# A hybrid DeltaNet/S5 decoder block on eight cores: decay columns paired, J's product ahead of the second taps, y's rows moved by DMA, z's first tiles behind y, DVE's two-source operations as STT

## The chip, the cores and the metric

One Trainium2 chip, a program on all 8 of its NeuronCores. Each core computes its own 128 of the 1024 positions and sends nothing to another core: it gets the sequence up to its last position, padded in front, and a mask. The metric is the device time of the slowest core in microseconds, the median of several runs. Engines: TensorE (PE, matmul; PEld its weight loads), VectorE (DVE), ScalarE (ACT), GpSimd (POOL) and SyncE (SP, which here issues most DMAs).

## The reference, cut to what matters

```python
h = rmsnorm(x) * (1.0 + scale) + shift           # scale, shift, gate from c @ w_ada + b_ada
proj = h @ w_in
qkv, z_a, beta_in, a_in, u_s5, z_b, gate_a, gate_b = split(proj)
y_a = deltanet_branch(qkv, z_a, beta_in, a_in, ...)   # 8 heads: conv, chunked delta rule, gated norm
y_b = s5_branch(u_s5, z_b, ...)
merged = sigmoid(gate_a) * y_a + sigmoid(gate_b) * y_b
x = x + gate * (merged @ w_out)
return rmsnorm(x) * final_norm_w

def deltanet_branch(...):
    beta = sigmoid(beta_in)                       # 8 columns
    g = -exp(a_log) * softplus(a_in + dt_bias)    # 8 columns
    ...
def s5_branch(...):
    y = s5_scan(u, ...)                           # complex diagonal recurrence, 32 groups of 16 channels
    gy = gelu(y)
    y = gy * sigmoid(gy @ glu_w + glu_b)
    return (y * silu(z)) @ w_proj
```

All is float32. D_MODEL is 1024, the S5 width 512, SEQ 1024.

## The kernel before, in words

The program is a row of blocks; at a block's end all engines meet. The blocks are phase A (block 1: norm, the S5 branch's input projection and scan, and the decay and beta columns), block 4 (`c4`: GELU, GLU, silu gate and projection of S5), the heads (`c5`: eight DeltaNet heads) and the tail (`c7`). Each engine works off its own list in the order in which it is written, with semaphore waits written by hand.

A product of full precision is made as three passes of fp32r operands (`product3`, L168 to L172): high by high, high by low, low by high. Weights come as tiles of 512 KB (`load_w`, L142; a ring of three slots `raw` in front, other places later). ScalarE makes a tile's high half (`split_hi`), GpSimd its low half (`split_lo`, L165).

Phase A, in the order of TensorE's list (L621 to L787):
- The modulation and h's transposes; `h_lo` (L341) makes the low halves of h, six on DVE and two on GpSimd. Then the input projection of u, tiles 0 to 3, L663.
- `un`, half of it copied by ScalarE (L524), half by DVE (L925), is turned by L669. DVE comes to its copies only after the tables for the S5 powers (`table_start`, `table_double`, L832 to L851, in `tab2`), L914, the output powers of two quarters (L424 to L428), `first_weights` and the skip terms (L905). GpSimd meanwhile makes low halves and output powers of its own. DVE's chains wait after every step.
- For each of four quarters: weights, kernel taps, chunk states (L679 to L705). SP moves the taps into `dg` with 32 DMAs within SBUF (L466).
- J's first product (L726); the decay and beta columns (`decay_and_beta`, L708): 16 columns `baH`, `baL` against all of h, 48 products of 512 columns, with J's second product (L730) between the halves. DVE's state steps (L952 to L964) begin after that product.
- ScalarE copies the 16 rows (L545), TensorE turns them (L736), makes the taps of y's first two quarters (`y_taps`, L748), J's third product (L761) from DVE's `t2`, and after DVE's SS (L964) the states (`y_states`, L753).
- ScalarE copies each quarter of y out as 16 rows (L557). `y_rows` (L763) brings it to 128 rows with eight products by a selection matrix `sel` into one PSUM bank (L770). Behind the third quarter stand the four products of the decay's cumulative sums (L783 to L786).

SP's list at the end of phase A (L468 to L473): the taps' moves, tiles 4 to 6 (the z tiles 0 to 2), then a wait for `g_stored`.

Block 4: SP loads tiles 7 to 13 and the heads' first three. DVE clears `gateB` (L1090), then makes `hO`, the core's own columns of h (L1091). TensorE makes z from tiles 4, 5, 6 and 9 (`z_rows`, L1027 to L1033), with the turned GELU and the GLU product (L1048) between them. GELU (L1068 to L1098) reads y from PSUM. Then silu, gate and projection (L1060).

Of the kernel before, what the change touches and what calls it, by code (L numbers as in the profile page):

```python
# [5 lines left out]
P = 128  # L6
D = 1024
T = 1024
OWN = T // CORES
HEADS, HD = 8, 128  # L10
KT = D // P
# [83 lines left out]
def build_program(nc, a, out, g_dram):  # L95
    ctx = ExitStack()
    with ctx:
# [7 lines left out]
        cst = sb("cst", [P, NCONST, P])  # L105
        raw = sb("raw", [P, RW, D])
        wH = sb("wH", [P, RS, D], F32R)
        wL = sb("wL", [P, RS, D], F32R)
# [59 lines left out]
        def product3(pe, dst, lh, ll, rh, rl, first, last):  # L168

            pe.matmul(dst, lh, rh, start=first, stop=False)  # L170
            pe.matmul(dst, lh, rl, start=False, stop=False)  # L171
            return pe.matmul(dst, ll, rh, start=False, stop=last)  # L172

# [67 lines left out]

        def s5_angle(dve, link, n):
            tt = dve.tensor_tensor
# [17 lines left out]
        def s5_factor(dve, link, n, are, aim):  # L261
            tt = dve.tensor_tensor
# [23 lines left out]
        def s5_rotations(dve, link):  # L286
            tt = dve.tensor_tensor
# [6 lines left out]
        def s5_powers(dve, link, n, are, aim, pw):  # L294
            tt = dve.tensor_tensor
# [20 lines left out]
        with ExitStack() as c1:  # L316
# [24 lines left out]
            def h_lo(eng, k):  # L341
                eng.wait_ge(hH_done, k + 1)
                ins = eng.tensor_tensor(hL[:, k, :], xT[:, k, :], hH[:, k, :].bitcast(F32), ALU.subtract)
                ins.then_inc(hL_pool if k in HL_POOL else hL_dve, 1)
# [6 lines left out]
            sel = s1("sel", [OC, STEP * OC + STEP])  # L351
# [39 lines left out]
            baT = s5c[0:2 * HEADS, :, :, :].rearrange("p a g i -> p (a g i)")  # L391
# [13 lines left out]
            y_turned = sem("y_turned")  # L405
# [24 lines left out]
            with nc.Block() as block:  # L430
                @block.sync
                def _(sp):
# [24 lines left out]
                    sp.dma_start(sel[:, :], a["sel"]).then_inc(ba_in, 16)  # L457
# [13 lines left out]
                    for t in range(RW + 1, TILE_LATE + 1):  # L471
                        load_w(sp, t)
# [3 lines left out]
                def _(act):  # L476
# [42 lines left out]
                    act.wait_ge(ba_in, 64)  # L519
# [25 lines left out]
                    act.activation(baT, ps[0:2 * HEADS, 6:8, :].rearrange("p a b -> p (a b)"), ACT.Copy).then_inc(ba_copied, 1)  # L545
# [75 lines left out]
                def _(pe):  # L621
# [86 lines left out]
                    def decay_and_beta(i):  # L708
# [25 lines left out]
                    pe.wait_ge(ba_copied, 1)  # L734
                    for n in range(NT):
                        tr = pe.transpose(ps[:, 2, n * 16:(n + 1) * 16], baT[:, n * P:(n + 1) * P], cst[0:16, IDENT, 0:16])  # L736
                    tr.then_inc(ba_t, 1)

# [24 lines left out]
                    def y_rows(i):  # L763

                        if i == 0:
                            pe.wait_ge(J_copied, 1)
                            pe.wait_ge(ba_in, 64)
                        pe.wait_ge(yo_done, 2 * i + 2)
                        for j in range(STEP):
                            mm = pe.matmul(ps[:, YB, i * P:(i + 1) * P], sel[:, STEP - 1 - j:STEP - 1 - j + P], yo[i % NY][:, j, :, :].rearrange("c g i -> c (g i)"),  # L770
# [1439 lines left out]
```

## Time and profile before

| | |
|---|---|
| median of 3 runs | 705.61 us (704.2 to 707.49) |
| the profiled execution | 712.58 us |
| its span on the slowest core (core 4 of 8) | 710.5 us |
| spans of the eight cores | 699.5 to 710.5 us |
| busy, core 4: PE, PEld | 632.6 us (89%), 476.5 us (67%) |
| busy, core 4: DVE, ACT, POOL | 479.6 us (68%), 262.4 us (37%), 167.3 us (24%) |
| DMA | 67.41 MB, mean 95 GB/s |

The span is the time from a core's first to its last instruction; the execution's own time is taken outside and is some 2 us longer. Busy time is the time in which an engine executes; a matmul's end is modelled, so neighbours overlap in the rows. The product of two float32 operands (not fp32r) shows as two instructions, so eight in a row are four products. The granted clock is a share of full speed. A row of the timeline gives start, time, engine, line, operation, output and inputs, count, and in brackets the idle time before it with what ended it.

### The profile page before, as it was taken

To read this page: it belongs to the slowest core of one execution; us is meant where nothing else is said; L and a number is where in the kernel's file an instruction comes from. 1 tells how busy PE (TensorE), PEld (TensorE's weight loads), DVE (VectorE), ACT (ScalarE), POOL (GpSimd) and SP (SyncE) were. 2 spreads that over 40 slices of the span, in tenths; PEclk is the share of its full clock that TensorE was granted. 3 is DMA by queue.
4 is the path that set the end of the run, shared out by engine and by line. 5 is a ranking of instruction groups with operands and counts; after the bars stand their busy time and mean duration, and the time that the engine had idled before them with its cause. 6 is when DMAs were issued, how large, how long until landed. Compare 5 with 4: busy or idle time off the path is not lost. (4 is left out here: it accounts for less than half of the span.)

```text
span 710.5 us, 9913 instructions; the slowest of 8 cores (699.5 to 710.5 us)
## 1 busy us (share of the span) xinstructions
PE 632.6 (89%) x3482; PEld 476.5 (67%) x3482; DVE 479.6 (68%) x1303; ACT 262.4 (37%) x644; POOL 167.3 (24%) x130
## 2 busy tenths in 40 slices
PE   2849699599898899999999999999999999999974
PEld 2433599586485377877877887878778877575531
DVE  2689899847302225688888878888888788875132
ACT  3535410132031244644355345453563444322110
POOL 1023394473000113402213124032221211101000
PEclk9977688678886899999999999999999999999998
DMA  8846100013205383501203105021030030447573
GB/s 270 260 154 199 43 1 0 1 18 51 89 3 177 104 231 129 147 32 56 93 2 99 51 1 129 21 79 71 1 90 1 7 112 3 154 166 228 197 204 122
DMA packets 22787, 67.41 MB, mean 95 GB/s; under 512 B 7361, under 2 KB 7697, under 8 KB 21714
## 3 DMA queue, kind: packets, MB, share of 16 engines
q1 hardware_dynamic: 21216, 63.05, 29.2%
q10 hardware_dynamic: 1522, 3.72, 1.7%
q8 instruction: 28, 0.46, 0.3%
q14 instruction: 21, 0.17, 0.1%
HBM read 65.03 MB, written 0.56 MB: 92 GB/s over the span
## 5 line engine op out<-in xcount | busy, mean ns | idle before, releaser
L170 PE MATMUL ps<-hH,wH 128*128 128x512 f32 (+1 forms) x320 | 132.0, 412 | 1.6 <-PEq L1015 1.4
L172 PE MATMUL ps<-hH,wL 128*128 128x512 f32 (+1 forms) x320 | 118.5, 370 | 0.0
L171 PE MATMUL ps<-hL,wH 128*128 128x512 f32 (+1 forms) x320 | 118.1, 369 | 0.0
L165 POOL TENSOR_TENSOR wL<-raw,wH 128x1024 fp32r<-128x1024 f32 x27 | 65.5, 2429 | 176.3 <-ACT wH L160 176.3
L170 PEld LDWEIGHTS ps<-hH,wH 128*128 128x128 f32 x320 | 60.8, 190 | 10.9 <-issue 4.9
L172 PEld LDWEIGHTS ps<-hH,wL 128*128 128x128 f32 x320 | 60.3, 189 | 10.8
L1580 ACT ACTIVATE xs<-ps,cols 128x128 f32<-128x128 f32 x56 | 20.6, 367 | 118.1 <-PE ps L1433 118.0
L171 PEld LDWEIGHTS ps<-hL,wH 128*128 128x128 f32 x320 | 60.9, 190 | 4.3
L1758 DVE SCALAR_TENSOR_TENSOR kc<-cin_k,cw,kc 128x1024 f32<-128x1024 f32 x24 | 30.8, 1282 | 13.0 <-ACT kc L1513 12.4
L1706 POOL TENSOR_TENSOR dec<-dec,cst 128x128 f32<-128x128 f32 x8 | 3.6, 455 | 141.4 <-ACT dec L1558 141.4
L638 PE MATMUL ps<-wada,p 128*128 128x512 f32 x64 | 34.1, 691 | 2.2 <-DMA wada<-in_wada_dram 2.1
L1394 PE MATMUL ps<-R,X 64*64 64x64 f32 (+1 forms) x384 | 33.4, 238 | 2.3 <-ACT R L1587 2.3
L1394 PEld LDWEIGHTS ps<-R,X 64*64 64x64 f32 (+1 forms) x384 | 31.1, 154 | 5.3 <-ACT R L1587 3.9
L170 PE MATMUL ps<-wH,hH 128*128 128x512 f32 x64 | 28.6, 448 | 6.5 <-DVE p L801 6.5
L627 PE MATMUL ps<-cst,xr 128*128 128x128 f32 x64 | 12.7, 368 | 23.9 <-DVE xr L795 23.9
L160 ACT ACTIVATE wH<-raw 128x1024 fp32r<-128x1024 f32 x28 | 29.6, 1060 | 9.7 <-DMA eye<-in_eye_dram 5.6
L1241 PE MATMUL ps<-raw,hO 128*128 128x512 f32 x60 | 31.0, 607 | 0.2
L1758 DVE SCALAR_TENSOR_TENSOR vc<-cin_v,cw,vc 128x1024 f32<-128x1024 f32 x24 | 30.7, 1278 | 0.3
L1827 DVE TENSOR_TENSOR ps<-ps,R 128x8 f32<-128x8 f32 (+14 forms) x120 | 28.0, 233 | 4.1
L1829 DVE TENSOR_TENSOR R<-R,ps 128x8 f32<-128x8 f32 (+14 forms) x120 | 26.6, 222 | 4.1
L1433 PEld LDWEIGHTS ps<-rb,Y 128*128 128x128 f32 x112 | 19.2, 188 | 14.8 <-DVE rb L1881 6.8
L1881 DVE SCALAR_TENSOR_TENSOR rb<-ps,csc,vb 128x128 f32<-128x128 f32 x56 | 19.5, 349 | 14.2 <-PE ps L1415 14.0
(410 smaller groups left out, 1399.0 us busy)
## 6 DMA issues: line engine op xcount, KB each, us to landing
raw<-in_w_dram SPq DMA_DIRECT2D x63, 512.0 KB, 4.6
wada<-in_wada_dram SPq DMA_DIRECT2D x8, 1024.0 KB, 6.6
rg<-g_scratch SPq DMA_DIRECT2D x8, 512.0 KB, 7.2
gtan<-in_wgate_dram SPq DMA_DIRECT2D x8, 512.0 KB, 4.2
xr<-in_x_dram ACTq DMA_DIRECT2D x5, 512.0 KB, 8.5
kc<-in_w_dram SPq DMA_DIRECT2D x4, 512.0 KB, 8.5
xr<-in_x_dram SPq DMA_DIRECT2D x3, 512.0 KB, 6.7
Y<-in_w_dram SPq DMA_DIRECT2D x2, 512.0 KB, 9.5
```

What stands on the lines that cost most here:

```text
L160: act.activation(w_parts(t)[0], raw_of(t), ACT.Copy).then_inc(w_hi, 1)
L165: ins = eng.tensor_tensor(lo, raw_of(t), hi.bitcast(F32), ALU.subtract)
L170: pe.matmul(dst, lh, rh, start=first, stop=False)
L171: pe.matmul(dst, lh, rl, start=False, stop=False)
L172: return pe.matmul(dst, ll, rh, start=False, stop=last)
L638: mm = pe.matmul(ps[:, 4 + f % 2, :], cB[:, r * KT // 2 + k, :], wada[:, u % RA, k, :], start=(r == 0 and k == 0), stop=(r == 1 and k == K ...
L1241: mm = pe.matmul(acc_bank(name), hO[:, k, :], raw_of(t)[:, u % 2 * CW:(u % 2 + 1) * CW], start=(k == 0), stop=(k == KT - 1))
L1394: mm = pe.matmul(lev_y(g)[0:r, n, :], X[0:r, GT * g + n, 0:r], R[0:r, GT * g + n, :], start=True, stop=True)
L1580: act.activation(xs[:, :], AP, ACT.Copy, scale=col(h, C_ES, n)).then_inc(S["xs_done"], 1)
L1758: dve.scalar_tensor_tensor(acc[:, :], src[:, o + tap:o + tap + w], cw[:, h, SOFF[s] + tap:SOFF[s] + tap + 1], acc[:, :], ALU.mult, ALU.add ...
L1827: tt(row16(w), row16(w), N16[:, :, i:w].to_broadcast([P, NT, w]), ALU.mult).then_inc(S["sub_done"], 1)
L1829: tt(X16[:, :, 0:w], X16[:, :, 0:w], row16(w), ALU.add).then_inc(S["sub_done"], 1)
```

## The change

- Phase A's decay: `baH` and `baL` lie side by side as `baP`, 32 columns. One pass of h's high half gives rows 0 to 15 (high) and 16 to 31 (low); a second pass with `baH` and h's low half adds to rows 0 to 15. DVE sums the two sets after the turn.
- `tab2` and `baP` lie in tile 2's slot of the ring. So DVE waits for tile 2's low half before `table_start`, ScalarE before `baH`, and SP loads tile 5 into the slot only after state step 2 and the decay products.
- J's third product stands after the first quarter's taps and the turned columns, ahead of the second quarter's taps.
- `y_rows`, `sel` and its load go. SP moves each quarter of y from its 16 rows to the 128 rows of `y4`, which lies in `wH`'s place; GELU reads `y4` in SBUF.
- `hO` lies in place from the start; DVE makes it ahead of its wait for J's second product. `z_rows` of tiles 4, 5 and 6 stand at the end of phase A.
- In block 4 ScalarE begins with GELU's square; DVE clears `gateB` after GELU, and the row's load is issued after GELU's turn.
- DVE's `tensor_tensor` in phase A becomes `scalar_tensor_tensor` with a factor of 1.0, but for operations with four dimensions and a few others.
- The tail uses semaphores of the heads again; `in7`, `sq7_done` and `out_stored` go.

```diff
+        raw_at = nc.sbuf_base
         raw = sb("raw", [P, RW, D])
+        hO = sb("hO", [P, KT, OWN])
+        y_at = nc.sbuf_base
         wH = sb("wH", [P, RS, D], F32R)
+        y4 = nc.alloc_sbuf_tensor_at("y4", [P, S5W], F32, offset=y_at)
...
+        def two_sources(dve):
+            return lambda out, x, y, op: dve.scalar_tensor_tensor(out, x, 1.0, y, ALU.mult, op)
...
-            tt = dve.tensor_tensor
+            tt = two_sources(dve)
...
-            tab2 = s1("tab2", [P, 2, GROUPS, STEP])
+            tab2 = raw[:, 2, 0:2 * GROUPS * STEP].rearrange("p (a g k) -> p a g k", a=2, g=GROUPS)
-            baH = s1("baH", [P, KT, 2 * HEADS], F32R)
-            baL = s1("baL", [P, KT, 2 * HEADS], F32R)
+            baP = nc.alloc_sbuf_tensor_at("baP", [P, KT, 4 * HEADS], F32R, offset=raw_at + (2 * D + 2 * GROUPS * STEP) * 4)
+            baH, baL = (baP[:, :, n * 2 * HEADS:(n + 1) * 2 * HEADS] for n in range(2))
...
-                    sp.dma_start(sel[:, :], a["sel"]).then_inc(ba_in, 16)
...
-                    for t in range(RW + 1, TILE_LATE + 1):
-                        load_w(sp, t)
+                    load_w(sp, RW + 1)
+                    load_w(sp, TILE_LATE)
+                    sp.wait_ge(state, 2)
+                    sp.wait_ge(ba_full, 1)
+                    load_w(sp, RW + 2)
+                    for i in range(CT):
+                        sp.wait_ge(yo_done, 2 * i + 2)
+                        sp.dma_start(y4[:, i * P:(i + 1) * P],
+                                     yo[i % NY].rearrange("c j g i -> c j (g i)")).then_inc(y_moved[i % NY], 16)
                     sp.wait_ge(g_stored, 16)
...
+                    wait_lo(act, TILE_U + 2)
                     act.activation(baH[:, :, :], baW, ACT.Copy).then_inc(baH_done, 1)
...
-                            act.wait_ge(y_turned, i - NY + 1)
+                            act.wait_ge(y_moved[i % NY], 16 * (i // NY))
...
-                                mm = product3(pe, ps[0:2 * HEADS, 6 + n, :], baH[:, k, :], baL[:, k, :], hH[:, k, n * HALF:(n + 1) * HALF],
-                                              hL[:, k, n * HALF:(n + 1) * HALF], k == 0, k == KT - 1)
+                                cols_, rows2, rows1 = slice(n * HALF, (n + 1) * HALF), ps[0:4 * HEADS, 6 + n, :], ps[0:2 * HEADS, 6 + n, :]
+                                if k < KT - 1:
+                                    pe.matmul(rows2, baP[:, k, :], hH[:, k, cols_], start=(k == 0), stop=False)
+                                mm = pe.matmul(rows1, baH[:, k, :], hL[:, k, cols_], start=False, stop=False)
+                                if k == KT - 1:
+                                    mm = pe.matmul(rows2, baP[:, k, :], hH[:, k, cols_], start=False, stop=True)
...
-                    for i in range(NY):
-                        y_taps(i)
+                    y_taps(0)
+                    pe.wait_ge(ba_copied, 1)
+                    for n in range(NT):
+                        tr = pe.transpose(ps[:, 2, n * 4 * HEADS:(n + 1) * 4 * HEADS], baT[:, n * P:(n + 1) * P], cst[0:4 * HEADS, IDENT, 0:4 * HEADS])
+                    tr.then_inc(ba_t, 1)
                     pe.wait_ge(state, 9)
                     pe.matmul(ps[:, 3, :], cst[:, JSWAP, :], flat(t2), start=True, stop=True).then_inc(J_full, 1)
+                    y_taps(1)
...
-                        if i:
-                            y_rows(i - 1)
...
-                    y_rows(CT - 1)
+                    pe.wait_ge(own_ready, 1)
+                    for n in range(3):
+                        z_rows(pe, n)
...
+                    wait_lo(dve, TILE_U + 2)
                     table_start(ct2, st2)
...
+                    dve.tensor_tensor(hO[:, :, :], hH[:, :, T - OWN:T].bitcast(F32), hL[:, :, T - OWN:T].bitcast(F32), ALU.add).then_inc(own_ready, 1)
                     dve.wait_ge(J_full, 2)
...
-                    dve.tensor_copy(ba.rearrange("p n c -> p (n c)"), ps[:, 2, 0:2 * HEADS * NT]).then_inc(ba_nat, 1)
+                    dve.tensor_reduce(ba, ps[:, 2, 0:4 * HEADS * NT].rearrange("p (n a c) -> p n c a", n=NT, a=2), AX, ALU.add).then_inc(ba_nat, 1)
...
-                    pe.wait_ge(own_ready, 1)
-                    z_rows(0)
-                    z_rows(1)
                     pe.wait_ge(gelu_dve, 3)
                     for k in range(CT):
                         tr = pe.transpose(ps[:, 6, k * P:(k + 1) * P], gy[:, k * P:(k + 1) * P], ident)
                     tr.then_inc(turned, 1)
-                    z_rows(2)
...
+                    for n in range(NY):
+                        act.wait_ge(y_moved[n], 16 * CT // NY)
+                    act.activation(th4[:, :], y4[:, :], ACT.Square).then_inc(gelu_act, 1)
                     act.dma_start(cG[:, :], a["cT"]).then_inc(gate_in, 16)
-                    act.wait_ge(gate_zero, 1)
-                    act.dma_start(gateB[0:1, :], a["bgate"]).then_inc(gate_in, 16)
-                    act.activation(th4[:, :], yp, ACT.Square).then_inc(gelu_act, 1)
```

## Rows read from the trace of the kernel before

**Rows 1.** Cores: span and mean granted clock of two of the eight.
```profile
core 0: 699.5 us, clock 0.965
...
core 4: 710.5 us, clock 0.926
```

**Rows 2.** Core 4 by stage: stretch, length, five engines busy, PEclk, DMA share, GB/s.
```profile
187.90:218.60 30.70, 29.78 (x205) 24.10 (x203) 2.85 (x13) 8.01 (x15) 0.00 (x0) 0.80 0.01 2
218.60:250.20 31.60, 24.80 (x49) 10.54 (x49) 9.35 (x10) 6.56 (x9) 2.41 (x2) 0.75 0.52 158
250.20:680.00 429.80, 415.05 (x2599) 325.56 (x2599) 322.23 (x1032) 184.51 (x512) 89.95 (x74) 1.00 0.29 87
```

**Rows 3.** Timeline of TensorE, core 4: the turn of `un`.
```profile
139.31 6.73 PE L669 MATMUL ps<-cst,xT 128*128 128x128 f32 x32 [7.81 <-DVE xT L925]
```

**Rows 4.** Timeline of DVE, core 4, beside GpSimd's work.
```profile
84.56 2.48 DVE L878 SCALAR_TENSOR_TENSOR xT<-mask,modT,xT 128x1024 f32<-128x1024 f32 x1 [0.97 <-ACT xT L507]
...
93.01 2.00 DVE L836 COPY tab<-q 128x32 f32<-128x32 f32 x1
...
99.64 0.19 DVE L828 TENSOR_TENSOR q<-q 128x32 f32<-128x32 f32 x1
99.87 1.92 DVE L829 SCALAR_TENSOR_TENSOR q<-q 128x32 f32<-128x32 f32 x1
```

**Rows 5.** Timeline of GpSimd, core 4, the same stretch.
```profile
83.56 2.39 POOL L343 TENSOR_TENSOR hL<-xT,hH 128x1024 fp32r<-128x1024 f32 x1 [8.54 <-ACT hH L510]
...
91.59 5.72 POOL L165 TENSOR_TENSOR wL<-raw,wH 128x1024 fp32r<-128x1024 f32 x2
...
99.64 2.10 POOL L425 TENSOR_TENSOR wada<-s5c,cb 128x1024 f32<-128x1024 f32 x1
```

**Rows 6.** Timeline of TensorE, core 4: decay, J, taps, states, y's rows.
```profile
180.03 0.43 PE L171 MATMUL ps<-hL,baH 128*16 128x512 f32 x1
...
185.81 0.43 PE L172 MATMUL ps<-hH,baL 128*16 128x512 f32 x1
187.35 0.71 PE L736 MATMUL ps<-cst,s5c 16*128 16x16 f32 x8 [1.10 <-ACT s5c L545]
187.99 4.37 PE L748 MATMUL ps<-xT 128*16 128x128 f32 x32
192.29 1.34 PE L761 MATMUL ps<-wada,cst 128*128 128x512 f32 x2
194.48 4.38 PE L753 MATMUL ps<-p,wada 128*16 128x128 f32 x32 [0.85 <-DVE wada L964]
198.79 2.42 PE L770 MATMUL ps<-s5b,sel 16*128 16x128 f32 x16
...
215.71 2.82 PE L770 MATMUL ps<-s5c,sel 16*128 16x128 f32 x16
```

**Rows 7.** Timeline of DVE, core 4: its waits for J's second and third product.
```profile
180.05 0.39 DVE L952 TENSOR_TENSOR wada<-tab,ps 128x224 f32<-128x224 f32 x1 [4.29 <-PE ps L730]
...
193.74 0.69 DVE L964 TENSOR_TENSOR wada<-wada,ps 128x512 f32<-128x512 f32 x1 [8.42 <-PE ps L761]
```

**Rows 8.** Line L466, core 4: the taps' moves within SBUF, issue to landing.
```profile
DMA to landing us min/median/max: 1.8/2.1/2.8
```

**Rows 9.** DMA issues of core 4 from 218 to 262 us: count, size, median to landing.
```profile
raw<-in_w_dram SPq DMA_DIRECT2D x12, 512.0 KB, 5.5
...
eye<-in_eye_dram SPq DMA_DIRECT2D x1, 8.0 KB, 5.0
```

**Rows 10.** Timeline of TensorE, core 4, in block 4.
```profile
221.15 6.72 PE L1032 MATMUL ps<-raw,hO 128*128 128x512 f32 x8 [2.62 <-DVE hO L1091]
...
229.87 3.60 PE L1048 MATMUL ps<-raw,gT 128*128 128x512 f32 x8
```

**Rows 11.** Timeline of all engines, core 4: GELU's first and last operation.
```profile
220.59 0.60 ACT L1068 ACTIVATE th<-ps 128x512 f32<-128x512 f32 x1 [5.95 <-DVE gateB L1090]
...
223.32 0.69 DVE L1098 SCALAR_TENSOR_TENSOR gy<-th,ps 128x512 f32<-128x512 f32 x1 [0.70 <-ACT th L1070]
```

More of the change, by code:

```diff
@@ L172, in product3, with z_rows @@
             return pe.matmul(dst, ll, rh, start=False, stop=last)
+        def z_rows(pe, n):
+            t = TILES_ZB[n]
+            wait_landed(pe, t)
+            for kk in range(2):
+                k = 2 * n + kk
+                mm = pe.matmul(ps[:, 0, :], hO[:, k, :], raw_of(t)[:, kk * CW:(kk + 1) * CW], start=(k == 0), stop=(k == KT - 1))
+            mm.then_inc(w_used, 1)
         gstack = ExitStack()
@@ L261, in s5_factor @@
         def s5_factor(dve, link, n, are, aim):
-            tt = dve.tensor_tensor
+            tt = two_sources(dve)
             dve.wait_ge(par_act, 4)
@@ L286, in s5_rotations @@
         def s5_rotations(dve, link):
-            tt = dve.tensor_tensor
+            tt = two_sources(dve)
             for _r in range(3):
@@ L294, in s5_powers @@
         def s5_powers(dve, link, n, are, aim, pw):
-            tt = dve.tensor_tensor
+            tt = two_sources(dve)
             for m in (1, 2, 4):
@@ L342, in h_lo @@
                 eng.wait_ge(hH_done, k + 1)
-                ins = eng.tensor_tensor(hL[:, k, :], xT[:, k, :], hH[:, k, :].bitcast(F32), ALU.subtract)
-                ins.then_inc(hL_pool if k in HL_POOL else hL_dve, 1)
+                if k in HL_POOL:
+                    eng.tensor_tensor(hL[:, k, :], xT[:, k, :], hH[:, k, :].bitcast(F32), ALU.subtract).then_inc(hL_pool, 1)
+                else:
+                    two_sources(eng)(hL[:, k, :], xT[:, k, :], hH[:, k, :].bitcast(F32), ALU.subtract).then_inc(hL_dve, 1)
             p1 = s1("p1", [P, GROUPS, STEP + 1, GI])
@@ L404, in build_program @@
             dg_in = [sem(f"dg_in{n}") for n in range(NK)]
-            y_turned = sem("y_turned")
+            y_moved = [sem(f"y_moved{n}") for n in range(NY)]
             g8 = lambda i: slice(i * CG, (i + 1) * CG)
@@ L757, in _ @@
                     pe.wait_ge(ksb_done, 2 * CT)
-                    for i in range(NY):
-                        y_taps(i)
+                    y_taps(0)
[3 more added lines that the diff above has]
+                    tr.then_inc(ba_t, 1)
                     pe.wait_ge(state, 9)
                     pe.matmul(ps[:, 3, :], cst[:, JSWAP, :], flat(t2), start=True, stop=True).then_inc(J_full, 1)
+                    y_taps(1)
                     pe.wait_ge(state, 10)
[L763 to L770, printed above, removed]
-                                           start=(j == 0), stop=(j == STEP - 1))
-                        mm.then_inc(y_turned, 1)
                     for i in range(CT):
@@ L817, in _ @@
                     link = s5_links(dve, n_par)
-                    tt = dve.tensor_tensor
+                    tt = two_sources(dve)
                     m = [0]
@@ L894, in first_weights @@
                     def first_weights():
-                        tt(v4(dgw), Bb(0, 0), Av(ua, 0), ALU.mult).then_inc(w_ready, 1)
-                        tt(v4(tmp), Bb(1, 0), Av(va, 0), ALU.mult).then_inc(w_ready, 1)
+                        dve.tensor_tensor(v4(dgw), Bb(0, 0), Av(ua, 0), ALU.mult).then_inc(w_ready, 1)
+                        dve.tensor_tensor(v4(tmp), Bb(1, 0), Av(va, 0), ALU.mult).then_inc(w_ready, 1)
                         dve.wait_ge(w_ready, 2)
-                        tt(v4(dgw), v4(dgw), v4(tmp), ALU.add).then_inc(w_ready, 1)
+                        dve.tensor_tensor(v4(dgw), v4(dgw), v4(tmp), ALU.add).then_inc(w_ready, 1)
                         dve.wait_ge(w_ready, 3)
@@ L1026, in _ @@
                 def _(pe):
-                    def z_rows(n):
-                        t = TILES_ZB[n]
-                        wait_landed(pe, t)
-                        for kk in range(2):
-                            k = 2 * n + kk
-                            mm = pe.matmul(ps[:, 0, :], hO[:, k, :], raw_of(t)[:, kk * CW:(kk + 1) * CW], start=(k == 0), stop=(k == KT - 1))
-                        mm.then_inc(w_used, 1)
-                    pe.wait_ge(own_ready, 1)
-                    z_rows(0)
-                    z_rows(1)
                     pe.wait_ge(gelu_dve, 3)
@@ L1101, in _ @@
                     dve.wait_ge(gate_in, 48)
-                    dve.scalar_tensor_tensor(y4[:, :], ps[:, 2, :], 0.5, glub[:, :], ALU.mult, ALU.add).then_inc(pre_glu, 1)
+                    dve.scalar_tensor_tensor(glu_in[:, :], ps[:, 2, :], 0.5, glub[:, :], ALU.mult, ALU.add).then_inc(pre_glu, 1)
                     dve.wait_ge(glu_act, 1)
@@ L2034, in _ @@
                     sp.wait_ge(Z["res_dve"], 4)
-                    sp.dma_start(out, sq[:, :]).then_inc(Z["out_stored"], 16)
-                    sp.wait_ge(Z["out_stored"], 16)
+                    sp.dma_start(out, sq[:, :]).then_inc(g_stored, 16)
+                    sp.wait_ge(g_stored, 32)
                 @block.tensor
@@ L2079, in _ @@
                     act.wait_ge(Z["res_dve"], 2)
-                    act.activation(sq[:, :], yb[:, :], ACT.Square, accum_out=ss7[:, :]).then_inc(Z["sq7_done"], 1)
+                    act.activation(sq[:, :], yb[:, :], ACT.Square, accum_out=ss7[:, :]).then_inc(Z["so_done"], 1)
                 @block.gpsimd
```

57 lines of the change are left out of this document (25 added, 32 removed).

## The prediction

> **What bounds the kernel now.** I read four views, in this order. First the cores: the slowest, core 4, takes 710.5 us at a mean granted clock of 0.926, core 0 takes 699.5 at 0.965 [rows 1]; the cores differ by the clock that TensorE got ahead of the heads, not by their work. Then the span of core 4 by stage: the heads, 250.2 to 680, run at 1.00 with TensorE busy 415 of 430 us, and nothing in the change touches them. The two stretches in front, 187.9 to 218.6 and 218.6 to 250.2, are at 0.80 and 0.75 [rows 2]. So whatever makes the heads begin earlier comes off the total one for one, and I only have to follow TensorE from about 130 us to the heads' start at 250.2. Third, TensorE in order of time: it has work nearly throughout, and its waits name the next limit: 7.81 us for DVE's copies of `un` [rows 3], the waits round J's third product, and the start of block 4. The execution shown took 712.58 us beside its span of 710.5; the median of the runs is 705.61. The sum is made against 712.58 and then carried to the median.
>
> **The change part by part**, on core 4.
>
> *STT for tensor_tensor on DVE.* I take 0. The hope could only be that DVE no longer waits for GpSimd. The trace already holds STTs with two SBUF sources beside a GpSimd operation: L829 took 1.92 us at 99.87 while GpSimd's L425 ran from 99.64 to 101.74, and L828, same shape, 0.19 in the gap just before; the 1024-column L878 took 2.48 at 84.56 while GpSimd's L343 ran from 83.56 to 85.95 [rows 4, 5]. Both end just after the GpSimd operation does, as tensor_tensor does. Alone the forms cost nearly the same, so bounds are a few tenths either way; the case that STT escapes is a rival.
>
> *tab2 and the paired baP in tile 2's place.* DVE's second tables now wait until tile 2's low half is made; so does ScalarE's baH, and GpSimd's baL behind it, but GpSimd gets to that only behind both its output powers, so there it is covered. GpSimd makes the low halves of tiles 2 and 3 from 91.59, 5.72 for the two [rows 5], so tile 2's is done by about 95, and DVE's tables start there. Up to then DVE now does two memsets and waits 2.00 us for GpSimd with its first copy [rows 4]. Queued behind the wait is all of DVE's chain up to the `un` copies, for which TensorE waits [rows 3], so any delay is paid. One to three small operations less get through between GpSimd's; at about 0.2 each, as L828, I take +0.5. Bounds: 0, and +2.1, one GpSimd operation such as L425 [rows 5], if DVE misses a whole gap. The Trainium skill ("SBUF — State Buffer", Who interferes with whom) says that the pair of ports is an exclusive lock and that whoever issues second blocks fully; taken strictly, this step would cost +2.1 and the sum below would be -11.8 instead of -13.4. The trace agrees on the lock, but L828 shows a second operation slipping through [rows 4].
>
> *Paired decay columns.* 48 products of 512 columns become 32: the low columns ride as further rows of the same pass. From 180.03 to 185.81 lie 22 starts, 0.263 each [rows 6]. Sixteen fewer: **-4.2**. Half of it lies ahead of J's second product, for which DVE sat idle 4.29 us [rows 7], half behind it; both are on the path. The sum of the rows of ba becomes a reduce of 256 elements instead of a copy of 128, some 0.1, which only beta's columns see.
>
> *J ahead of the second taps.* Now from the last decay product's end, 186.24, TensorE waits for ScalarE's copy (1.10), turns ba, makes both taps (4.37) and only then J (192.29); DVE's SS at 193.74 releases the states at 194.48: 8.2 us [rows 6, 7]. After: taps 0 (2.2, covering the wait for the copy), transposes 0.65, J about 0.9, taps 1 (2.2, covering SS), 5.9 in all; t2 would be done by then, since DVE starts earlier by the first half of the decay's saving. **-2.3.** hO's sum (1.2 us of DVE) moves into DVE's wait for J [rows 7]; if that wait shrank below it, it would cost up to 1.2.
>
> *y's rows by DMA.* The four groups of selection products go: 2.42 at 198.79, 2.82 at 215.71, two of the same size between [rows 6], 10.1 busy, some 0.3 of it overlap: **-9.8**. In their place SP issues four copies of 64 KB. Such copies within SBUF (the taps' moves) landed 1.8 to 2.8 us after issue [rows 8]. The last starts when y's last tile is copied out, about 1.1 us after the last states, and lands some 3.5 us after them; the z products cover it. SP's copies stand behind tile 5's load, which waits for state 2 and for the decay products; both come before the first y. If a copy took as long as a tile's load in a full queue (5.5) [rows 9], 0.7 would show. One load, `sel`, is gone. Tile 5 is loaded later than now, but still well before its use, over 10 us by these sums.
>
> *z's first tiles behind y.* Six products, 12 passes, move from block 4 into the end of this one. At full clock a pass is 3.60/8 = 0.45 [rows 10]: 5.4; at 0.81 6.7; I take **+6.0**. Their cold start goes with the move: TensorE now follows the states without a pause.
>
> *Start of block 4.* Now: 218.53, when the last selection product ends, to 229.87, the first GLU product: 11.3 us [rows 6, 10]. In it DVE clears gateB and makes hO first, then come eight z passes at mostly the low clock (6.72) while gelu is long done at 224.01 [rows 10, 11]. After: about 0.3 for the block's change, then gelu, 3.4 us from Square to its last product [rows 11], transposes and their copy 1.4 (as L736's 0.71 and Square's 0.60 [rows 6, 11]): 5.1, against tiles that land 5.5 after issue in the median [rows 9], the block's first ones, GLU's, at the front of the queue. **-6.2.** gateB's clearing and its load come behind gelu; the load has 3 to 6 us before DVE's GLU sum waits for it, and 8 KB landed after 5.0 in a busy queue [rows 9], so 0 to +1.5; I take +0.2.
>
> *The low clock moves on to GLU.* After a pause of 2.62 us TensorE's first eight passes took 6.72, against 3.60 for eight behind them [rows 10]: most of the first eight at the lower of its two levels, 1.2 GHz, the others at 2.4. After the change the pause is longer, about 4 us, and GLU's eight passes stand behind it: +3.1 at most, 0 if the clock holds; I take **+2.4**. The semaphores reused in the tail add no instruction: 0.
>
> **Sum:** 0.5 - 4.2 - 2.3 - 9.8 + 6.0 - 6.2 + 0.2 + 2.4 = **-13.4** on core 4: 712.58 to 699.2. A core that got the full clock saves less, since the products removed are shorter there: the TensorE terms (-4.2 - 9.8 + 6.0 = -8.0) times 0.81 make -6.5, the sum -11.9. The other runs, 7 us under the one profiled, lie between the two kinds, so I take -12.6: **693.0 us**.
>
> **Rivals.** *STT does escape GpSimd.* Then DVE's tables no longer crawl beside GpSimd, and TensorE's wait of 7.81 [rows 3] shrinks to some 2.5 that four copies of Square's length take: 5.3 more, and more yet on a core with a faster TensorE: about 687. Against it: the two STTs that waited. *A transfer takes the place of the work removed:* y's last copy, gateB's row or GLU's tiles land late, as the busy queue's 5.5 and 5.0 against 2.1 allow [rows 8, 9]; with DVE a whole GpSimd operation late besides (1.6 over the 0.5) 4 to 6 us of the gain go: about 698. *Nothing arrives at the end:* the heads could wait for loads that don't come earlier; but their first loads are issued at their block's start, which moves with it, and in block 4 the DMA engines are busy 0.52 of 31.6 us [rows 2], 16 us of a block that still takes over 20: about 705. *Slower:* the granted clock. Core 4 stood at 0.80 until 218.6 and at 1.00 in the heads [rows 2]. If fewer pauses kept the lower clock on into the heads, each busy microsecond there would cost 0.23 more; from 55 us of heads at 0.81 the gain is gone, 75 us give about 710. Against it: the heads are at 1.00 with TensorE 97% busy [rows 2], so dense work alone does not bring it. The Trainium skill ("TensorE: Matmul & The Clock Gate", Seeing it yourself) states a limiter that takes a whole die to 13/16 of the clock under dense matmuls and holds it while the load lasts. By that the heads would not be at 1.00; the measurement decides.
>
> **How the numbers follow.** The forecast has 0.75, with a range of its own of 689 to 696.5 (GLU at full clock -2.4 and the runs' own spread of 1.5 below; +1.6 for a lost gap, +1.2 for hO, +0.7 for a slow copy above). STT escaping 0.06, a late transfer 0.13, no gain 0.03, slower 0.03. The range 686.5 to 698.5 leaves out the last two and the ends of the others. Within 0.5%, 3.5 us, is about what a measurement of this kernel can't tell from no change. Faster: 0.94; same: 0.03; slower: 0.03.
>
> **What would show it.** Right: 32 decay products at the same spacing; J's third product ahead of the second taps; no selection products; z's six products directly behind the states; GLU's first product about 5 us after block 4 starts, at the low clock; the heads beginning 12 to 13 us earlier and taking the same time. DVE's STTs between 95 and 113 still at about 2 us where GpSimd runs. Wrong: those STTs at 0.2; ScalarE's Square waiting for y's copies; TensorE's wait for `un` grown by over 1 us; a granted clock under 1.00 in the heads.

## The result, and the profile after

The changed kernel takes **696.73 us** in the median of 15 runs (694.84 at the lowest); the ratio to the kernel before is **0.9874, with a 95% interval of 0.9841 to 0.9907**. Of 705.61 us that is 8.9 us, where 12.6 were forecast: the direction came as predicted and most steps did too; the size did not, because the start of block 4 was priced too cheaply. The execution profiled took 703.56 us, its span 701.5 on its slowest core. In some executions of every kernel here TensorE of a few cores is granted less clock ahead of the heads, so below I compare spans over the cores whose mean granted clock was 0.95 or more ("full-clock cores"): 690.6 us on the mean for the changed kernel (106 core spans), 700.0 to 700.2 for the one before (172).

The cores first, then two cores by stage (columns as in [rows 1] and [rows 2]): core 2, whose clock is that of core 4 in [rows 1], and core 7 at full clock.

```profile
core 0: 685.6 us, clock 0.965
core 1: 693.5 us, clock 0.956
core 2: 701.5 us, clock 0.926
...
core 7: 689.5 us, clock 0.960
```

```profile
172.80:188.90 16.10, 16.10 (x78) 8.32 (x77) 11.37 (x18) 2.07 (x4) 2.95 (x3) 0.81 0.37 116
...
209.70:239.25 29.55, 18.36 (x36) 7.85 (x37) 8.27 (x9) 6.59 (x9) 2.38 (x2) 0.75 0.53 169
239.25:672.00 432.75, 416.13 (x2601) 325.72 (x2602) 322.80 (x1033) 185.80 (x514) 90.95 (x74) 1.00 0.27 87
```

```profile
170.20:184.00 13.80, 13.80 (x78) 7.46 (x77) 11.26 (x18) 1.89 (x3) 3.05 (x3) 1.00 0.47 136
...
201.30:227.70 26.40, 17.59 (x38) 7.63 (x37) 7.99 (x9) 6.82 (x9) 2.41 (x2) 0.81 0.62 192
```

The heads are still at 1.00; block 4 is below that on both cores. TensorE's rows of core 2 that answer to [rows 3], [rows 6] and [rows 10] (core 2 was granted the clock that core 4 had there):

```profile
141.27 5.47 PE L695 MATMUL ps<-cst,xT 128*128 128x128 f32 x32 [8.06 <-DVE xT L945]
...
182.68 2.27 PE L773 MATMUL ps<-xT 128*16 128x128 f32 x16
184.88 0.72 PE L786 MATMUL ps<-cst,s5c 32*128 32x32 f32 x8
185.54 1.34 PE L789 MATMUL ps<-wada,cst 128*128 128x512 f32 x2
186.81 2.27 PE L773 MATMUL ps<-xT 128*16 128x128 f32 x16
188.91 4.38 PE L778 MATMUL ps<-p,wada 128*16 128x128 f32 x32
...
203.09 6.59 PE L184 MATMUL ps<-raw,hO 128*128 128x512 f32 x12
213.55 1.12 PE L1048 MATMUL ps<-cst,gy 128*128 128x128 f32 x4 [3.87 <-DVE gy L1105]
217.76 6.04 PE L1055 MATMUL ps<-raw,gT 128*128 128x512 f32 x8 [3.10 <-DMA raw<-in_w_dram]
```

J's product (L789) stands ahead of the second taps and no wait is left in that stretch; the selection products are gone; z's twelve passes (L184) follow the states at once. But GLU (L1055) waited 3.10 us for a tile, which the forecast had landed in time, and its eight passes took 6.04 where [rows 10] have 3.60. The granted clock was low there. On core 7, in the turn of gelu's output, behind a pause of 3.87 us, it was 0.50, the lower of TensorE's two levels (1.2 GHz); in GLU 0.67, in the output products 0.82 (last column but two):

```profile
205.18:206.98 1.80, 1.11 (x5) 0.71 (x5) 0.91 (x1) 0.60 (x1) 0.00 (x0) 0.50 1.22 271
206.98:212.40 5.42, 5.42 (x9) 2.41 (x10) 0.00 (x0) 0.00 (x0) 0.00 (x0) 0.67 0.93 286
...
217.70:226.40 8.70, 8.63 (x16) 3.59 (x16) 2.23 (x1) 2.15 (x3) 2.36 (x1) 0.82 0.10 39
```

On DVE and SP, core 2, the rows that answer to [rows 4], [rows 7] and [rows 8]: two small STTs still take 4.56 us beside GpSimd's L444 and L445, J's second product is waited for 0.86 us behind hO's sum, and the four copies of y land in 2.3 to 2.4 us.

```profile
109.38 4.56 DVE L258 SCALAR_TENSOR_TENSOR tables<-raw,q 128x64 f32<-128x64 f32 x2
...
176.50 1.23 DVE L971 TENSOR_TENSOR hO<-hH,hL 128x1024 f32<-128x1024 f32 x1
178.59 0.82 DVE L258 SCALAR_TENSOR_TENSOR wada<-raw,ps 128x224 f32<-128x224 f32 x2 [0.86 <-PE ps L760]
```

```profile
109.34 2.04 POOL L444 TENSOR_TENSOR wada<-s5c,cb 128x1024 f32<-128x1024 f32 x1
111.46 2.40 POOL L445 TENSOR_TENSOR p<-p,wada 128x1024 f32<-128x1024 f32 x1
```

```profile
DMA to landing us min/median/max: 2.3/2.3/2.4
```

Since TensorE works through these stages one behind another, each term has its stage. The table gives the mean over the full-clock cores of a profile, in us, worked out from the starts and ends of TensorE's groups: the decay products with what lies between them; from their end to the first states' product; the states with the later taps; from the last states' end to GLU's first product; GLU; from its end to the first output product; from there to the heads' first product; and the heads to the end of the span. "Again" is a second profile of the changed kernel.

```
                cores  decay  to states  states  to GLU   GLU  to output  output  heads to end
before              4  12.34       7.27   16.14   15.31  3.60       5.37    9.13        462.07
changed             6   8.67       5.20   11.92   11.34  5.47       5.42   10.24        461.79
changed, again      8   8.66       5.20   11.92   12.07  6.03       5.27   10.16        461.87
```

From the decay products' start to the heads it is 69.2 us before, 58.3 and 59.3 after: 10.9 and 9.9 less. The heads take the same.

### The profile page after: what moved, and what is told of

Its sections match the earlier page's. It is cut to its first block and busy times, and to the rows that moved or that the text cites. A ratio compares the mean times of both kernels' runs of the same rounds, so it can differ in the third digit from the quotient of the medians.

```text
span 701.5 us, 9757 instructions; the slowest of 8 cores (685.6 to 701.5 us)
## 1 busy us (share of the span) xinstructions
PE 618.1 (88%) x3402; PEld 465.5 (66%) x3402; DVE 478.3 (68%) x1303; ACT 262.7 (37%) x644; POOL 167.6 (24%) x130
## 5 line engine op out<-in xcount | busy, mean ns | idle before, releaser
L175 PEld LDWEIGHTS ps<-hH,wH 128*128 128x128 f32 x320 | 60.8, 190 | 10.9 <-issue 4.9
L165 ACT ACTIVATE wH<-raw 128x1024 fp32r<-128x1024 f32 x28 | 29.6, 1060 | 10.9 <-DMA eye<-in_eye_dram 5.4
L653 PEld LDWEIGHTS ps<-cst,xr 128*128 128x128 f32 x64 | 10.4, 189 | 29.5 <-DVE xr L814 17.5
```

What stands on the lines that cost most here:

```text
L165: act.activation(w_parts(t)[0], raw_of(t), ACT.Copy).then_inc(w_hi, 1)
L653: tr = pe.transpose(ps[:, 2 * (n % 2) + k // 4, k % 4 * P:(k % 4 + 1) * P], xr[:, n % RX, k * P:(k + 1) * P], ident)
```

## The experiments

My theory once the traces lay side by side: everything up to the states is as forecast, and what is missing is lost in block 4, in three places: GLU's tiles land late, the lower clock covers more than GLU, and z ahead of the block's start keeps gelu and the loads waiting. The rivals: that STT or the new wait on tile 2 changed something in phase A after all, or that block 4's losses are one cause seen thrice. All kernels below are edits of the changed kernel. For each: the mean span of its full-clock cores, and the executions in which all eight cores were such.

```
                         ratio to before [95%]     full-clock mean (n)   executions with all eight
before, beside them                                700.0 to 700.2 (172)  704.2 to 707.9
changed                  0.9874 [0.9841, 0.9907]   690.6 (106)           694.8 to 697.2
e8_after_again           0.9848 [0.9780, 0.9917]   690.7 (30)            695.1, 696.4, 697.8
e4_tensor_tensor         0.9864 [0.9846, 0.9882]   690.2 (38)            695.3, 696.2, 696.9
e7_no_wait               0.9866 [0.9789, 0.9943]   690.2 (24)            696.3
e3_glub_behind           0.9955 [0.9922, 0.9988]   689.6 (24)            none
e9_tiles_early           0.9832 [0.9762, 0.9903]   689.1 (26)            693.1, 694.5
e2_fill                  0.9871 [0.9821, 0.9921]   688.9 (28)            693.4, 694.1
e1_z_back                none                      686.3 (18)            692.4
e5_z_split               0.9802 [0.9733, 0.9871]   685.8 (30)            692.4, 692.8, 693.9
e6_z_split_fill          0.9769 [0.9676, 0.9862]   684.6 (28)            689.1, 690.1, 690.5
e10_all_four             0.9766 [0.9706, 0.9826]   682.9 (48)            687.8, 687.8, 690.0
```

**The changed kernel once more** (no edit), beside e5 to e7.

> The changed kernel itself once more, as the measure for the three runs beside it: 696 to 697.5, cores that got their full clock at 690 to 691 on the mean.

It came out so, and sets the measure: 690.7 against 690.6.

**STT undone.**

```diff
-            return lambda out, x, y, op: dve.scalar_tensor_tensor(out, x, 1.0, y, ALU.mult, op)
+            return dve.tensor_tensor
```

> The changed kernel with DVE's two-source operations of phase A as tensor_tensor again (the helper returns tensor_tensor; nothing else). Theory (STT waits for GpSimd as tensor_tensor does): TensorE's wait for the copies of un and the first turn's start within 0.5 us of the changed kernel's, the time within 0.7 us of it. Rival (STT escapes GpSimd, and part of the gain is its): TensorE's wait longer by 2 us or more, 698.5 or more.

From the end of DVE's last low half to its first copy of `un` (the chain that runs beside GpSimd) the mean of the eight cores is 44.46 us with STT and 44.45 without. The theory holds; STT is worth nothing here, as forecast. The Trainium skill ("SBUF — State Buffer", Who interferes with whom) names the port pair of DVE and GpSimd as one exclusive lock; this agrees for both forms of a two-source operation.

**No wait for tile 2's low half.**

```diff
-            ct2, st2 = (tab2[:, n, :, :] for n in range(2))
+            tabs = hO[:, 0:4, :].rearrange("p k t -> p (k t)").rearrange("p (a g k) -> p a g k", a=2, g=GROUPS)
+            ct2, st2 = (tabs[:, n, :, :] for n in range(2))
...
-                    wait_lo(dve, TILE_U + 2)
```

> The changed kernel with DVE's second tables in hO's place, which is written only later, so that DVE needn't wait for the low half of tile 2 (ScalarE still does with baP). The prediction's term for that wait is 0.5 us: theory: TensorE's first turn and the decay products begin 0 to 0.5 us earlier, the time the same within what can be told. Rival (the wait costs DVE a whole GpSimd operation): 1.5 to 2 us earlier, 694.5.

The same chain takes 44.25 without the wait, against 44.46 with it: the wait costs 0.2 us, of 0.5 forecast. The kernel before has 44.21.

**z's first tiles back in block 4.**

```diff
-                    pe.wait_ge(own_ready, 1)
-                    for n in range(3):
-                        z_rows(pe, n)
...
+                    pe.wait_ge(own_ready, 1)
+                    z_rows(pe, 0)
+                    z_rows(pe, 1)
                     pe.wait_ge(gelu_dve, 3)
...
                     tr.then_inc(turned, 1)
+                    z_rows(pe, 2)
```

> z's first three tiles go back into block 4, in the order they had before (two tiles ahead of the turn of gelu's output, the third behind it); all else as in the changed kernel, hO's early sum among it. My theory (the move of z is a loss inside a change that gains elsewhere: from the last states to GLU's first product the changed kernel takes 11.1 us on core 7, z 5.4 and 5.7 behind it, and GLU's tiles come up to 2.4 us late on core 2 besides): from the last states, about 1.4 to block 4's first z product, 6.4 for eight passes at the low clock, 0.6 for the turn, 1.9 for the third tile, 10.3 to GLU's first product, which then runs at the full clock (3.60 instead of 5.44) with its tiles landed: 2 to 4 us faster than the changed kernel, 693 to 695. Rival, the prediction's account (z behind y pays, since block 4's start got shorter by 6.2 for 6.0 of z): the same time as the changed kernel or up to 1 us more, 696.5 to 698.

Only one execution had all eight cores at full clock, so no ratio; but the full-clock cores lie 4.3 us under the changed kernel's. Timelines of core 7, of this kernel and then of the changed one:

```profile
200.52 3.67 PE L184 MATMUL ps<-raw,hO 128*128 128x512 f32 x8 [2.38 <-PEq L449]
205.17 0.66 PE L1048 MATMUL ps<-cst,gy 128*128 128x128 f32 x4 [0.98 <-DVE gy L1106]
205.67 1.88 PE L184 MATMUL ps<-raw,hO 128*128 128x512 f32 x4
207.38 3.60 PE L1056 MATMUL ps<-raw,gT 128*128 128x512 f32 x8
```

```profile
201.65 0.63 ACT L1074 ACTIVATE th<-y 128x512 f32<-128x512 f32 x1 [4.60 <-PEq L449]
...
205.18 1.12 PE L1048 MATMUL ps<-cst,gy 128*128 128x128 f32 x4 [3.87 <-DVE gy L1105]
```

In the changed kernel Square did not wait for y: it waited 4.60 us for its block to begin, and that waits for z's last pass. z lies ahead of gelu in series. Back in block 4 it lies beside gelu, and Square waits for y's last copy instead, 2.4 us on all eight cores. GLU starts 9.24 to 9.33 us after the last states on all eight (11.34 and 12.07 on the means as changed), with no wait for its first tile; the eight passes of z took 3.67 instead of the 6.4 I expected, GLU 3.60 to 3.88 on seven of eight cores. On the eighth GLU took 5.41, since its second tile came 1.6 us late. The theory holds, with a larger effect than I gave it: two of the three losses, the late tiles and GLU at the low clock, go with z's move. The third does not: the output products still took 8.52 to 10.11.

**z split.**

```diff
-                    for n in range(3):
-                        z_rows(pe, n)
+                    z_rows(pe, 0)
...
+                    z_rows(pe, 1)
+                    z_rows(pe, 2)
                     pe.wait_ge(gelu_dve, 3)
```

> z's first tile stays behind the states in the block before, its second and third go to block 4 ahead of the turn of gelu's output. Theory (the changed kernel loses since block 4, and with it Square, gelu and the loads of GLU's tiles, can't begin before z's twelve passes are through; with all of z in block 4 TensorE stood idle 2.5 us at the block's change): the first tile's 1.8 us lie in that idle time, block 4 starts about 2.6 us after the last states, GLU's first product comes 8.4 us after them (9.25 with all of z in block 4, 11.3 as changed), and runs at 3.6 to 3.9: cores that got their full clock 4 to 5 us under the changed kernel, about 686. Rival (the gain of the run before came from tiles that happened to land early, not from gelu beside z): GLU waits 1 to 2 us for its tiles, and the cores lie within 1 us of those with all of z in block 4 or above them, 686 to 689.

GLU starts 8.4 to 8.5 us after the states on six cores, as expected, and 8.9 and 9.3 on two that waited for a tile. GLU itself missed the 3.6 to 3.9 expected: it took 3.70 on two cores and 4.07 to 5.40 on the other six. The cores gain only 0.5 us on those before: part went to another wait. GLU's sum on DVE, which in e1 waited for gateB's row on three cores, now stands behind that row on all eight, as on core 7:

```profile
207.40 0.69 DVE L1111 SCALAR_TENSOR_TENSOR glu_in<-ps,glub 128x512 f32<-128x512 f32 x1 [6.12 <-DMA gateB<-in_bgate_dram]
...
212.31 10.06 PE L1068 MATMUL ps<-raw,yT 128*128 128x512 f32 x16 [0.69 <-ACT yT L1088]
```

From GLU's end to the output products it is 6.02 us, 5.27 to 5.42 as changed.

**Filling the pauses of the changed kernel.**

```diff
+                    def fill(n):
+                        for _ in range(n):
+                            pe.matmul(ps[:, 7, :], cst[:, IDENT, :], hO[:, 0:4, :], start=True, stop=True)
+
+                    fill(7)
                     pe.wait_ge(gelu_dve, 3)
...
+                    fill(1)
                     pe.wait_ge(turned_out, 1)
...
+                    fill(4)
                     pe.wait_ge(yg_done, 2)
...
+                    fill(1)
                     pe.wait_ge(turned_out, 2)
```

> The changed kernel with idle stretches of TensorE in block 4 filled by products into an unused bank of PSUM: 7 ahead of the wait for gelu, 1 ahead of the wait for its turned copy, 4 ahead of the wait for z's gate and 1 behind that turn. Theory (the pauses of 3.9 and 2.2 us let the granted clock fall, and GLU and the output products pay for it): GLU's eight products take 3.60 instead of 5.4 to 6.0, the turn 0.66 instead of 1.1, the output products 7.13 instead of 8.6 to 8.8, the start of the heads comes 3 to 4 us earlier on cores whose tiles landed: 693 to 694.5. Rival (the clock falls for a reason outside these pauses, or the fill delays what waits): those durations stay as they are, 696 to 698.

The durations came as the theory has them: GLU's products 3.7, the turn 0.60, the output products 7.1, each on seven of eight cores or more. But seven filling products are fourteen passes, and took 6.25 us on core 0 in a pause of 3.9: GLU began 13.13 us after the states. The fill also put back the load of gateB's row, which ScalarE issues behind gelu's turn: GLU's sum waited for that row on all eight cores, 0.7 to 3.7 us beyond GLU's end. So the gain was 1.7 us, not 3 to 4; the rival's second half, that the fill delays what waits, came beside the theory.

**The split z, with two filling products in the pause ahead of the output products.**

```diff
+                    for _ in range(2):
+                        pe.matmul(ps[:, 7, :], cst[:, IDENT, :], hO[:, 0:4, :], start=True, stop=True)
                     pe.wait_ge(yg_done, 2)
```

> As the run before it, and two filling products into an unused bank of PSUM in the pause of 2.2 us ahead of the turn of z's gate. Theory (the pauses ahead of the output products let the clock fall): the output products take 7.13 instead of 8.7, and the cores come out 1 to 1.7 us under those without the fill. Rival (their low clock comes from an earlier pause): 8.7 as without it, the same time.

Core 0:

```profile
207.59 1.88 PE L1060 MATMUL ps<-hO,cst 128*128 128x512 f32 x4
210.16 0.65 PE L1063 MATMUL ps<-cst,zs 128*128 128x128 f32 x4 [0.69 <-DVE zs L1121]
211.50 7.13 PE L1070 MATMUL ps<-raw,yT 128*128 128x512 f32 x16 [0.69 <-ACT yT L1090]
```

Seven of eight cores have 7.13, against 8.55 to 10.14 on all eight without the fill; the cores come out 1.2 us lower. The theory holds: work that computes nothing buys time.

**glub's load behind GLU's tiles.**

```diff
-                    sp.dma_start(glub[:, :], a["glub"]).then_inc(gate_in, 16)
                     for t in TILES_S5B:
                         load_w(sp, t)
+                        if t == TILES_GLU[-1]:
+                            sp.dma_start(glub[:, :], a["glub"]).then_inc(gate_in, 16)
```

> The changed kernel with the 256 KB load of glub issued behind GLU's two tiles instead of ahead of them. Theory (GLU's tiles are late since 1.25 MB have to land ahead of GLU's last product): the waits of GLU for a tile, 0.8 to 2.4 us longer than the 0.69 for ScalarE on four of the eight cores, shrink by about a microsecond each, GLU's sum doesn't wait for glub; 0 to 1 us faster, 696 to 696.7. Rival (the landing is set by the queue's latency and the other cores' traffic, not by the order): the same waits, the same time.

Inconclusive on the total: the ratio carries cores at a lower clock in every execution, and the full-clock cores lie 1.0 us lower. On three cores GLU's first tile was still 0.6 to 0.9 us late, and a fourth waited for its second, so the order is at most a part of it.

**GLU's tiles loaded in the block before**, into the place of low halves that are no longer read, ahead of y's copies.

```diff
+            if t in TILES_GLU:
+                return gluw[:, 2 * TILES_GLU.index(t), :]
...
                     load_w(sp, RW + 2)
+                    for t in TILES_GLU:
+                        load_w(sp, t)
                     for i in range(CT):
...
                     for t in TILES_S5B:
-                        load_w(sp, t)
+                        if t not in TILES_GLU:
+                            load_w(sp, t)
```

> The changed kernel with GLU's two tiles loaded in the block before, ahead of y's moves, into the place of two low-half tiles that are no longer read. Theory (the landing of GLU's tiles, 2.0 to 2.3 us behind ScalarE's copy on cores 1, 2, 5 and 6, sets the slowest core, and is the part of the shortfall that the forecast put down as covered): from the last states to GLU's first product 11.0 us on all eight cores; the mean over cores at their full clock 0.5 to 1 us lower, the slowest of them 1 to 2 us: 694.5 to 695.5. Rival (those cores are slowest for another reason, or y's moves now land behind the tiles): the same 695 to 697 or more, Square waiting for y.

GLU starts 11.02 to 11.03 us after the states on all eight cores; in the second profile of the changed kernel four had 11.03 and four 12.94 to 13.29. The full-clock cores are 1.5 us lower, the executions with all eight 693.1 and 694.5 against 694.8 to 697.8. GLU and the output products stay as slow as changed (5.59 and 10.39 in the columns above), so the late tiles are a loss of their own. In the second profile the four cores with a late tile have the four longest spans, but the tile is only part of that: these cores had come to the decay products 1.0 to 3.0 us behind the other core of their pair, and on the slowest, core 2, the heads took 465.3 us, 3.4 more than the mean.

**All of it**: the split z with its fill, the early tiles, gateB cleared beside gelu's Tanh and its row loaded ahead of the turned copy, one filling product ahead of the turn.

```diff
+                    dve.memset(gateB[:, :], 0.0).then_inc(gate_zero, 1)
                     dve.wait_ge(gelu_act, 2)
...
+                    act.wait_ge(gate_zero, 1)
+                    act.dma_start(gateB[0:1, :], a["bgate"]).then_inc(gate_in, 16)
                     act.wait_ge(turned, 1)
```

> The split z with its two filling products, and also: GLU's tiles loaded in the block before, gateB cleared beside gelu's Tanh and its row loaded ahead of the turned copy, and one filling product in the 1.0 us pause ahead of the turn. Theory (each wait that block 4 still shows is its own: tiles 0 to 1.4 us, gateB's row 0.5 to 1.3, GLU at the low clock 1.7 on half of the cores): GLU at 3.6 to 3.7 with no wait for a tile, its sum right behind it, the output products at 7.13: 1.5 to 2.5 us under the run without these three, 687.5 to 689. Rival (the loads only change places, and the next one is late): another DMA stands ahead of GLU's sum or of z's last tile, 689 to 691.

Core 5:

```profile
201.66 0.66 PE L1058 MATMUL ps<-cst,gy 128*128 128x128 f32 x4 [0.50 <-DVE gy L1118]
...
203.00 3.70 PE L1065 MATMUL ps<-gluw,gT 128*128 128x512 f32 x8 [0.69 <-ACT gT L1093]
...
206.74 0.69 DVE L1122 SCALAR_TENSOR_TENSOR glu_in<-ps,glub 128x512 f32<-128x512 f32 x1 [5.14 <-PE ps L1065]
...
211.97 7.13 PE L1079 MATMUL ps<-raw,yT 128*128 128x512 f32 x16 [0.69 <-ACT yT L1099]
```

The same two stretches of core 5, columns as in [rows 2]:

```profile
203.00:206.70 3.70, 3.70 (x9) 1.79 (x10) 0.00 (x0) 0.00 (x0) 0.00 (x0) 1.00 1.03 342
...
211.97:219.10 7.13, 7.13 (x16) 2.95 (x16) 2.52 (x1) 1.84 (x2) 2.34 (x1) 1.00 0.00 0
```

GLU 3.70 and the output products 7.13 on all eight cores, both at a granted clock of 1.00 on core 5; gateB's row is still waited for on two. The full-clock cores are 7.7 us under the changed kernel and 17.3 under the one before, the executions with all eight 687.8 to 690.0: the fastest kernel of this study.

## Why the prediction was right in direction and wrong in size

The step that failed is the start of block 4: the sum gave it 5.1 us from z's end to GLU's first product, with GLU's tiles landed by then, and the full-clock cores took 6.0 and 6.7 on the means of the two profiles, because the tiles landed late on half of the cores and the turn ran at the low clock. The second is the reach of the low clock, which the sum ended at GLU. Term by term, the forecast at full clock (its sum of -11.9 there), and what the stage table shows between "before" and the two profiles of the changed kernel:

- **tab2's wait**: +0.5, measured 0.2 by the run without it.
- **Paired decay**: 16 products less; -3.4 at full clock, -3.7 measured, and the spacing kept (0.23 on core 7, 0.26 on core 2).
- **J ahead of the second taps**: -2.3, measured -2.1; hO fitted into DVE's wait for J.
- **STT**: 0, measured 0. One reading behind it was loose: L878 [rows 4] ends 1.1 us after GpSimd's operation, not just after it; the run with STT undone decides the term.
- **y by DMA, z behind y and the start of block 4**: together -9.8 x 0.81 + 6.0 x 0.81 - 6.2 = -9.3, measured -8.2 and -7.5 (states and "to GLU"). Taken apart on the full-clock cores: the selection products gave 8.6, more than the 7.9 forecast. z cost 5.4, as the prediction itself has it at full clock, where its sum, scaling 6.0 by 0.81, had 4.9. The block's start went from 10.9 to 6.0 and 6.7, a gain of 4.9 and 4.2 for the 6.2 forecast. This is the first step that failed: "5.1, against tiles that land 5.5 after issue ..., the block's first ones, GLU's, at the front of the queue". I took 5.1 from z's end to GLU's first product and called the tiles covered. Without any late tile it is 5.7 on the full-clock cores (the turn at the low clock adds 0.46; on core 0, whose turn took 0.66, it is 5.2), and the tiles come 0.7 to 2.4 us late on half of the cores. The trace of before could have told: its GLU tiles had eight passes of z in front of them [rows 10], which the change takes away, and 5.5 was the median of a whole stretch [rows 9], not of tiles behind a 256 KB load.
- **The low clock moves on to GLU**: +2.4, measured +1.9 and +2.4 (+2.0 with the tiles early, e9). Right, but the step stopped too early: the output products lose another 1.0 to 1.1. On all eight cores of the changed kernel they take 8.6 to 9.8; before, 7.13 on five of eight, as in the first row here (core 0), and 8.83 to 9.71 on the others (core 1).

```profile
229.48 7.13 PE L1060 MATMUL ps<-raw,yT 128*128 128x512 f32 x16 [0.69 <-ACT yT L1078]
```

```profile
229.12 9.68 PE L1060 MATMUL ps<-raw,yT 128*128 128x512 f32 x16 [0.69 <-ACT yT L1078]
```

- **gateB's row**: +0.2, measured 1.0 on one core of the first profile (core 5), which is about 0.2 on the mean, and nothing on the others, since GLU was later still; it became the next wait as GLU came earlier, on three cores in e1 and on all eight in e5.

So of 3.7 us too much, about 1.1 to 1.8 are y, z and block 4's start together, 1.0 the output products, and 0.7 the carry from core 4 to the median (12.6 for 11.9); the rest, 0.2 to 0.9 us, these runs do not assign. The two terms that were mis-sized most are the start of block 4 and the reach of the low clock. The rival of a transfer that takes the place was right in one of its three transfers, GLU's tiles; gateB's row came late on one core, and y's last copy was hidden behind z and showed only where z was moved back (e1, e5). Its mechanism came beside the forecast's, not instead of it. The granted clock in the heads stayed at 1.00, and STT did not escape GpSimd.

One thing the sum hid. It set +6.0 for z against -6.2 for block 4's start and took that as part of the same gain. They are one choice, and a bad one: e1 shows that z's move by itself costs 4.3 us of what the rest of the change brings (18 full-clock core spans; from the decay products to the heads it is 54.9 us against 58.3 and 59.3). z was priced as work moved from one place on the path to another; in block 4 it had been partly cover, for gelu and for the landing of tiles.

Not settled: why the output products run at the low clock on all cores of the changed kernel when before, behind the same pauses of 2.21 and 0.69 us, only three of eight did. That filling the pause gives it back is shown; what makes the clock fall there is not. Pairing, J's order and y's copies were read from their stages and not run alone.

## What to carry to other kernels

Before moving work ahead of a block's border, ask what at the other side begins only once the block does: here a transfer landed in 2.3 us was "covered" by 5.4 us of products that in the old place had covered gelu and a megabyte of loads. In this kernel a wait of TensorE was paid for by the products behind it, which ran at the low clock, and further behind than the first group; price them all, or fill the pause with passes that end before the wait does. And a tile at the front of the queue is not landed: take its own landing time, on the worst core.

## What the runs showed of the hardware

Which core gets its tiles late follows a pattern. In the second profile of the changed kernel the cores in question are 1, 2, 5 and 6: one of each pair (0, 1), (2, 3), (4, 5), (6, 7), and in each pair the one that came to block 4 later, each core's time counted from its own first instruction. In the five profiles whose block 4 has this order (changed, changed again, e4, e7, and e3 with glub behind the tiles), the later core of a pair is the one whose GLU waits longer for its first tile in 19 of 20 pairs (in the other, neither waits). Issue to landing of the tiles issued up to 206 us in the second profile, seven on core 0 and then five on core 1; the shortest time of each, 3.6 and 7.1, is that of GLU's first tile:

```profile
DMA to landing us min/median/max: 3.6/7.2/10.7
```

```profile
DMA to landing us min/median/max: 7.1/9.7/11.7
```

